# Hybrid pooling and gated-linear-attention layer on eight cores: the modulated input of later token pairs from a channel-major copy of x

### Which function is being tuned?

```python
def rmsnorm(x, gain):
    y = x * lax.rsqrt(jnp.mean(x * x, axis=-1, keepdims=True) + EPS)
    return y * gain

def hybrid_layer(x, c, ...):
    mod = jax.nn.silu(c) @ w_ada + b_ada
    shift, scale, gate = jnp.split(mod, 3, axis=-1)
    h = rmsnorm(x, g_norm) * (1.0 + scale[:, None]) + shift[:, None]
    z = h @ w_in                                   # 1024 -> 7184
    (pv, pg, q, k, v, gg, a_low, mg_pool, mg_gla) = jnp.split(z, SPLIT_POINTS, axis=-1)
    y_pool = mix(causal_multiscale_pool(pv)) * pool_scale * silu(pg)
    log_a = log_sigmoid(a_low @ w_alpha_up + b_alpha) / 16
    o = rmsnorm(gla_chunked(q, k, v, log_a), g_gla_head)
    y_gla = o * silu(gg)
    merged = sigmoid(mg_pool) * (y_pool @ w_pool_out) + sigmoid(mg_gla) * (y_gla @ w_gla_out)
    return x + gate[:, None] * (merged @ w_out)    # then rmsnorm with g_final
```

### What does the change do?

For pairs 1 to 3 the transposes go. The host also gives x channel-major (`x_t`). Four rows are staged at once, and `xs` only sums their squares. `xd` makes, for each 128 tokens, a diagonal of the inverse roots in two bf16 parts; `rb` multiplies them by a matrix of ones, so that every partition holds the roots of all 512 tokens; ScalarE copies the result to SBUF. `xr` multiplies each channel block by the roots on VectorE, four blocks at the end of the `mgg` products and four beside the first products with w_gla_out, and `xc` applies scale and shift on ScalarE into `hT`. In the head the columns `vc` wait for half a channel block at a time, and keep one block behind the adaLN products up to block 5 in place of 3.

```diff
-            at.setdefault(54 + 5 * s, []).append(("xs", p + 1, s))
-            at.setdefault(56 + 5 * s, []).append(("xm", p + 1, s))
+            at.setdefault(60 + 2 * s + 8 * (s // 4), []).append(("xs", p + 1, s))
+            at.setdefault(63 + 2 * s + 8 * (s // 4), []).append(("xd", p + 1, s))
+        at.setdefault(88, []).extend([("rb", p + 1, 0), ("rb", p + 1, 1)])
+        for k in range(4):
+            at.setdefault(90 + k, []).append(("xr", p + 1, k))
...
-        if p + 1 < NP and j % 2:
-            out.append(("xb", p + 1, j // 2))
+        if p + 1 < NP:
+            out += [("xc", p + 1, j)] + ([("xr", p + 1, 4 + j)] if j < 4 else [])
...
-        if p + 1 < NP and i % 2:
-            out.append(("xb", p + 1, 4 + i // 2))
...
-        out += [("ada", 0, j), ("mod", 0, j)] + ([("vc", 0, j - 1)] if 0 < j <= 4 else []) + ([("vc", 0, j)] if j >= 4 else [])
+        out += [("ada", 0, j), ("mod", 0, j)] + ([("vc", 0, j - 1)] if 0 < j <= 6 else []) + ([("vc", 0, j)] if j >= 6 else [])
...
-        xt = [view(r_w, 4096 * i, (D,), F32) for i in range(2)]
+        xt = [view(r_w, 4096 * i, (D,), F32) for i in range(4)]
+        xch = [view(r_w, (16384, 20480, 0, 4096)[k], (2 * T,), F32) for k in range(4)] + [view(r_qk, 4096 * k, (2 * T,), F32) for k in range(4)]
+        xraw = [view(r_w, 8192 + 2048 * k, (2, T), BF16) for k in range(8)]
+        xrb = [view(r_v, 2048 * a, (T,), F32) for a in range(2)]
...
# TensorE
-                    pe.wait_ge(S["mod"], i + 1)
                     for s in range(NACC):
+                        if s % 4 == 0:
+                            pe.wait_ge(S["mod"], 2 * i + s // 4 + 1)
...
+                elif st == "rb":
+                    pe.wait_ge(S["x_lo"], 8 * (p - 1) + 4 * i + 4)
+                    pe.matmul(bk(key), lhsT=ones[:, :], rhs=dhi[i].rearrange("p a b -> p (a b)"), start=True, stop=False)
+                    pe.matmul(bk(key), lhsT=ones[:, :], rhs=dlo[i].rearrange("p a b -> p (a b)"), start=False, stop=True).then_inc(S["rb_ps"], 1)
...
# ScalarE
+                elif st == "rb":
...
+                    act.copy(out=xrb[i], in_=bk(key)).then_inc(S["rb_sb"], 1)
+                elif st == "xc":
+                    act.wait_ge(S["x_raw"], n - 8)
+                    act.wait_ge(S["mgg_ps"], 16 * p)
+                    for a in range(2):
+                        m = act.activation(out=hT[a][:, i, :], in_=xraw[i][:, a, :], func=AF.Identity, scale=g1c[:, i:i + 1], bias=shc[:, i:i + 1])
+                    m.then_inc(S["xb_sb"], 1)
...
# VectorE
-                elif st == "xb":
...
-                    for kk in range(2):
-                        k = 2 * kp + kk
-                        m = dve.tensor_scalar(out=hT[a][:, k, :], in0=pT[:, kk, :], scalar1=g1c[:, k:k + 1], scalar2=shc[:, k:k + 1], op0=ALU.mult, op1=ALU.add)
-                    m.then_inc(S["xb_sb"], 1)
+                elif st == "xd":
...
+                    dve.tensor_scalar(out=dhi[i // 4][:, i % 4, :], in0=ident[:, :], scalar1=xrs[:, i:i + 1], scalar2=None, op0=ALU.mult).then_inc(S["x_hi"], 1)
+                    dve.wait_ge(S["x_hi"], n - 8)
+                    dve.scalar_tensor_tensor(out=dlo[i // 4][:, i % 4, :], in0=ident[:, :], scalar=xrs[:, i:i + 1], in1=dhi[i // 4][:, i % 4, :], op0=ALU.mult, op1=ALU.subtract).then_inc(S["x_lo"], 1)
+                elif st == "xr":
+                    dve.wait_ge(xc_in[i], 16 * p)
+                    dve.wait_ge(S["rb_sb"], 2 * p)
...
+                    dve.wait_ge(S["x_sq"], 8 * p + 8)
+                    for a in range(2):
+                        m = dve.tensor_tensor(out=xraw[i][:, a, :], in0=xch[i][:, a * T:(a + 1) * T], in1=xrb[a], op=ALU.mult)
+                    m.then_inc(S["x_raw"], 1)
...
# SyncE, after the last yp of a pair, after xs 0 to 5, and after o 7
-                    load_x(p + 1, 0)
-                    load_x(p + 1, 1)
+                    sp.wait_ge(S["l_out"], 6 * p + 6)
+                    for s in range(4):
+                        load_x(p + 1, s)
+                    load_channels(p + 1, 0)
+                    load_channels(p + 1, 1)
...
+                elif st == "xs" and p and i < 6:
+                    sp.wait_ge(S["x_sq"], n)
+                    if i < 4:
+                        load_x(p, i + 4)
+                    else:
+                        load_channels(p, i - 2)
+                elif st == "o" and i == 7 and p + 1 < NP:
+                    sp.wait_ge(S["o_ps"], n)
+                    for k in range(4, 8):
+                        load_channels(p + 1, k)
```

More of the change, by code:

```diff
@@ L27 @@
 COPIES = ("pv0", "pv1", "wo0", "wo1")
-PER = dict(xb=8, al=2, up=8, v=16, q=8, k=8, gg=16, pv=16, pg=16, mgp=16, wpo=16, mgg=16, wgo=16, wo=16,
+PER = dict(xb=8, rb=2, al=2, up=8, v=16, q=8, k=8, gg=16, pv=16, pg=16, mgp=16, wpo=16, mgg=16, wgo=16, wo=16,
            kt=8, sc=8, ot=8, o=8, d=8, fold=16, ga=2, ada=8)
@@ L185, in build_nc @@
     x_d = din("x", [NTOK, D])
+    xt_d = din("x_t", [NP, 8, 128, 2 * T])
     cols_d = din("cols", [128, 36])
@@ L241, in build_nc @@
         ident = sb("ident", [128, 128], BF16)
+        ones = sb("ones", [128, 128], BF16)
         trimask = sb("trimask", [128, 128], BF16)
@@ L298, in build_nc @@
         spg = [view(r_w, 18688 + 1024 * i, (T,), BF16) for i in range(4)]
-        xt = [view(r_w, 4096 * i, (D,), F32) for i in range(2)]
+        xt = [view(r_w, 4096 * i, (D,), F32) for i in range(4)]
         xn = [view(r_w, 8192 + 2048 * s, (D,), BF16) for s in range(8)]
         rows = [yo[m % NYO][:, :] if m < 8 * NP - 5 else view(r_w, 4096 * (m - 8 * NP + 5), (D,), F32) for m in range(8 * NP)]
+        xch = [view(r_w, (16384, 20480, 0, 4096)[k], (2 * T,), F32) for k in range(4)] + [view(r_qk, 4096 * k, (2 * T,), F32) for k in range(4)]
+        xraw = [view(r_w, 8192 + 2048 * k, (2, T), BF16) for k in range(8)]
+        xrb = [view(r_v, 2048 * a, (T,), F32) for a in range(2)]
+        dhi, dlo = ([tmp[2 - a][:, 256 * q:256 * (q + 1)].bitcast(BF16).rearrange("p (a b) -> p a b", a=4) for a in range(2)] for q in range(2))
         ps_bc, bg_bc = yo[0], yo[2]
@@ L308, in build_nc @@
         names = ["cols_in", "bc_in", "wal_in", "wup_in", "wal_sb", "wup_sb", "wg_in", "pool_set", "dve_set", "dve_zero", "sc", "scb", "colsum",
-                 "x_sq", "x_var", "x_rs", "x_xn", "adac", "mod", "ln", "scan", "dec", "edge",
+                 "x_sq", "x_var", "x_rs", "x_xn", "x_hi", "x_lo", "x_raw", "adac", "mod", "ln", "scan", "dec", "edge",
                  "h_in", "h_out", "l_out", "wsum", "fix", "psw", "pl", "yp", "v_act", "g_up", "s_bf", "sq", "var", "rs", "on",
@@ L323, in build_nc @@
         x_in = [es.enter_context(nc.semaphore(f"x_in{j}")) for j in range(8)]
+        xc_in = [es.enter_context(nc.semaphore(f"xc_in{j}")) for j in range(8)]
         r_in = [es.enter_context(nc.semaphore(f"r_in{j}")) for j in range(NYO + 5)]
@@ L353, in taken @@
                     eng.wait_ge(S["g_up"], n_of(old))
+                elif old[0] == "rb":
+                    eng.wait_ge(S["rb_sb"], n_of(old) - 2)
                 elif old[0] != "v":
@@ L408, in _ @@
                     if p:
-                        pe.wait_ge(S["xb_sb"], 8 * p + 4 * i + 4)
+                        pe.wait_ge(S["xb_sb"], 8 * p + 8)
                     else:
-                        pe.wait_ge(S["mod"], 8)
+                        pe.wait_ge(S["mod"], 16)
                         pe.wait_ge(S["wal_sb"], 1)
@@ L426, in _ @@
                     if p:
-                        pe.wait_ge(S["xb_sb"], 8 * p + 4 * (s // 4) + 4)
+                        pe.wait_ge(S["xb_sb"], 8 * p + 8)
                     for k in range(8):
@@ L518, in _ @@
                     act.wait_ge(x_in[i], 16 * (p + 1))
-                    act.activation(out=xn[i], in_=xt[i % 2] if p else x0[i], func=AF.Square, accum_out=xss[:, i:i + 1]).then_inc(S["x_sq"], 1)
+                    if p and i:
+                        act.wait_ge(S["x_sq"], n - 1)
+                    elif p:
+                        act.wait_ge(S["f_sq"], 8 * (p - 1))
+                    act.activation(out=junkf[:, :] if p else xn[i], in_=xt[i % 4] if p else x0[i], func=AF.Square, accum_out=xss[:, i:i + 1]).then_inc(S["x_sq"], 1)
+                elif st == "rb":
+                    act.wait_ge(S["rb_ps"], n - 2)
+                    act.wait_ge(S["d_ps"], 8 * p)
+                    act.copy(out=xrb[i], in_=bk(key)).then_inc(S["rb_sb"], 1)
[5 more added lines that the diff above has]
+                    m.then_inc(S["xb_sb"], 1)
                 elif st == "al":
@@ L522, in _ @@
                     if p:
-                        act.wait_ge(S["xb_ps"], 8 * p + 8)
+                        act.wait_ge(S["xb_sb"], 8 * p + 8)
                     act.copy(out=alT[i], in_=bk(key)).then_inc(S["al_sb"], 1)
@@ L527, in _ @@
                     act.wait_ge(S["up_ps"], n)
-                    act.wait_ge(S["xb_ps"], 8 * p + 8)
+                    if p:
```

(42 more changed lines are left out.)

### What did one profiled run look like?

The page is one execution under the profiler, slowest core; times in us unless marked ns, Lnnn a source line. Parts: engine busy times, 40 slices in busy tenths (PEclk is TensorE's granted clock), DMA queues, the critical chain, the costliest instruction groups (busy, mean ns, idle before and its releaser), DMA issues.

```text
span 1262.7 us, 22056 instructions; the slowest of 8 cores (1260.7 to 1263.0 us)
## 1 busy us (share of the span) xinstructions
PE 1221.8 (97%) x6564; PEld 598.1 (47%) x6564; DVE 612.3 (48%) x1000; ACT 491.5 (39%) x1051; POOL 346.9 (27%) x529
## 2 busy tenths in 40 slices
PE   2799999999999999999999999999999999999997
PEld 2345554454444455454444454545444444545443
DVE  5453565446573246353556326544357423635236
ACT  3063445342154445544035344453315444442302
POOL 5000344114420045221432015521341103531043
PEclk9999999999999999999999999999999999999999
DMA  9996923896479424762268634364227931383103
GB/s 209 169 184 104 179 35 68 155 192 143 98 175 222 85 36 67 133 150 86 37 165 176 191 68 68 61 158 117 68 63 187 212 91 34 68 179 73 67 1 133
DMA packets 28751, 148.56 MB, mean 118 GB/s; under 512 B 3360, under 2 KB 3616, under 8 KB 17632
## 3 DMA queue, kind: packets, MB, share of 16 engines
q0 software_dynamic: 11376, 78.12, 38.5%
q1 hardware_dynamic: 17264, 69.04, 16.4%
HBM read 204.29 MB, written 20.97 MB: 178 GB/s over the span
## 4 chain that ended last, share of the span: by engine, by line
PE 93%; DMA 4%; DVE 1%; issue 1%; POOL 0%; ACT 0%; SPq 0%; DVEq 0%; POOLq 0%; ACTq 0%
PE ps L373 68%; PE ps L470 8%; PE ps L429 8%; DMA yp<-w_ada 1%; PE ps L506 1%; PE ps L492 1%; PE ps L494 1%; PE ps L500 1%; DMA rw<-x 1%; DMA rqk<-x 1%; PE ps L398 1%; PE ps L384 1%; PE ps L447 1%; PE ps L482 1%; PE ps L422 1%
## 5 line engine op out<-in xcount | busy, mean ns | idle before, releaser
L373 PE MATMUL ps<-hT,slot 128*128 128x512 bf16 x2944 | 652.7, 379 | 2.2 <-ACT t L588 1.6
L373 PEld LDWEIGHTS ps<-hT,slot 128*128 128x128 bf16 x2944 | 285.5, 98 | 330.2 <-issue 3.5
L824 POOL DMA_DIRECT2D slot<-w_blocks x70 | 41.6, 596 | 403.9 <-PE ps L373 284.5
L470 PE MATMUL ps<-slot,t 128*128 128x512 bf16 x512 | 119.5, 379 | 0.0
L373 PE MATMUL ps<-sgg,slot 128*128 128x512 bf16 x512 | 117.0, 379 | 0.0
L373 PE MATMUL ps<-yp,slot 128*128 128x512 bf16 x512 | 113.9, 379 | 0.0
L429 PE MATMUL ps<-slot,hT 128*128 128x512 bf16 x456 | 104.9, 379 | 0.0
L900 POOL TENSOR_TENSOR t<-t,tmp 128x512 bf16<-128x512 bf16 x64 | 76.0, 1188 | 90.6 <-DVE tmp L791 90.6
L626 ACT ACTIVATE junkf<-yo 128x1024 bf16<-128x1024 f32 x27 | 28.4, 1052 | 146.2 <-DVE yo L803 146.2
L703 DVE TENSOR_TENSOR rqk<-ps,rw 128x512 bf16<-128x512 f32 x64 | 44.2, 691 | 82.6 <-PE ps L373 56.2
L770 DVE SCALAR_TENSOR_TENSOR G_f<-G_f,decay,ps 128x256 f32<-128x256 f32 x124 | 51.3, 475 | 57.0 <-PE ps L500 57.0
(11 more groups left out here) (129 smaller groups left out, 1308.9 us busy)
## 6 DMA issues: line engine op xcount, KB each, us to landing
slot<-w_blocks POOLq DMA_DIRECT2D x70, 1024.0 KB, 12.0
rw<-x SPq DMA_DIRECT2D x29, 512.0 KB, 9.1
yo<-x SPq DMA_DIRECT2D x27, 512.0 KB, 6.5
y<-yo SPq DMA_DIRECT2D x27, 512.0 KB, 5.0
slot<-wscr SPq DMA_DIRECT2D x12, 1024.0 KB, 5.3
rv<-x SPq DMA_DIRECT2D x4, 512.0 KB, 8.3
rqk<-x SPq DMA_DIRECT2D x4, 512.0 KB, 12.2
sgg<-w_ada POOLq DMA_DIRECT2D x4, 512.0 KB, 15.5
```

The costliest lines, as they stand in the source:

```text
L373: m = pe.matmul(bk(key), lhsT=slot[:, k, j * 128:(j + 1) * 128], rhs=rhs3[:, k, :], start=(k == 0), stop=(k == 7))
L470: m = pe.matmul(bk(key), lhsT=t1[s // 4][:, k, (s % 4) * 128:(s % 4 + 1) * 128], rhs=sl[:, k, :], start=(k == 0), stop=(k == 7))
L824: pool.dma_start(out=slots[num[(p, b)] % NSLOT][:, :, :].rearrange("p k n -> p (k n)"), in_=wb_d[WROW[b]]).then_inc(slot_in["cast", num[(p ...
```

### How fast was the old version?

| | before |
|---|---|
| time, median of 3 runs (lowest to highest) | 1437.06 us (1265.6 to 1521.77) |
| profiled execution, its own time | 1265.0 us |
| span in the profile, slowest core | 1263.0 us (all cores 1260.7 to 1263.0) |
| granted TensorE clock, mean of each core | 0.992 to 0.999 |

### Faster or slower?

The edit hardly moved the run time (+0.17%).

| | before | after |
|---|---|---|
| time, median of 20 runs | 1265.1 us | 1267.3 us |
| ratio after to before, 95% interval | | 1.0017 [1.001, 1.0023] |
| profiled execution, its own time | 1265.0 us | 1267.77 us |
| span, slowest core (range of the cores) | 1263.0 us (1260.7 to 1263.0) | 1266.2 us (1263.3 to 1266.2) |

In some executions the cores of a die show a lower granted clock and the time is longer: two of the first three runs of before were such, hence their median of 1437 us, and the ratio leaves them out. The changed kernel is not faster but slower, by a sixth of a per cent: within the 2% that was forecast, outside the range of 1249 to 1264 us.

A forecast was written before the change was run, and what follows sets the result against it. TensorE was taken to set the time, 93% of the chain that ended last. From 1265.0 us, 8.2 us off TensorE plus 2.5 us of head waits gives about 1254.5 us, range 1249 to 1264.

The forecast's parts named there:

- 8.2 us of TensorE's work: Pairs 1 to 3: 24 groups of eight transposes removed, 10.8 us, less 12 added 512-column matmuls, 2.6 us; net 8.2 us.
- The forecast that TensorE sets the time: Whole kernel: TensorE is 93% of the chain that ended last, so TensorE time removed is time gained.
- No waits worth a microsecond in the later pairs: Later pairs, kernel before: the chain that ended last was said to have no waits worth a microsecond there.
- The forecast of 2.5 us in the head: Head: starting columns on the first modulated half and lagging one more block saves about 2.5 of 4.6 us of waits.
- 2.1 us for each 1.7 us product, a lag of under 2 us that eight banks absorb: First w_gla_out products, four blocks: VectorE takes 2.1 us per 1.7 us product; eight banks absorb the lag, under 2 us.
- the 0.69 us for a multiply: Later pairs, off the path: 16 VectorE multiplies each near 0.69 us, about 11 us of some 300.
- The way named to the slower side: Later pairs: extra loads hold a weight block back some 12 us each, 36 us, about 1291 us; slower by over 2%: 0.04.
- ScalarE's passes were costed at 0.6 us: Later pairs, off the path: 16 ScalarE passes each near 0.6 us, about 10 us of some 300.

### Why was the prediction wrong?

The prediction was 1254.5 us, in a range of 1249 to 1264, from 1265.0; measured was 1267.3 us against 1265.1, a ratio of 1.0017 [1.001, 1.0023]. **The main cause:** the multiplies of the last four channel blocks stand beside the first products with w_gla_out, where, with two SBUF inputs each, they take turns with GpSimd's merges (the additions that make w_out's input from each w_gla_out product); VectorE falls over 4 us behind, the merges come late, and TensorE waits 8.6 us in all before the first w_out product of pairs 0 to 2. The longest wait, 5.6 us, comes with half clock, which costs the slowest core another 2.9 us (two products take 3.36 + 3.02 us in place of 2 x 1.73). Together 11.5 us; with those multiplies, and the ScalarE passes that follow them, moved to w_gla_out products 8 to 13 and nothing else altered, the time was 1256.0 us, 11.3 us less than with the change as made. The sum comes out as well: 1265.1, less 8.2 us of TensorE's work, plus 11.5 gives 1268.4 us, against 1267.3 measured.

- **The forecast that TensorE sets the time and that what it no longer does is worth its length was right.** 24 groups of eight transposes at 0.45 us less 12 long matmuls gave 8.2 us. With the late multiplies moved the kernel takes 0.9924 [0.99, 0.9948] of before, that is 6.6 to 12.6 us less; 8.2 lies inside.
- **"No waits worth a microsecond in the later pairs" overlooked one.** The profiled core of the kernel before waits 1.3 us once in pair 1 for a ScalarE result, and no core of the kernel with the late multiplies moved has this wait. It did not decide the outcome.
- **The forecast of 2.5 us in the head was wrong; it was worth nothing.** It took over half of the waits for the second modulated half of each channel block (4.6 us) as time to be had. They fell to 1.2 us, but waits for adaLN weights grew from 1.8 to 4.1 us, and the a_low projection, the first product behind the head, started at 57.08 us as against 57.09. With the head's part of the change alone the ratio is 0.9996 [0.9985, 1.0007]. A wait that goes is worth the time until the next input arrives, not its length.
- **The step that failed: for the four blocks multiplied beside the first w_gla_out products, "2.1 us for each 1.7 us product, a lag of under 2 us that eight banks absorb".** It failed three times over. First, the 0.69 us for a multiply came from operations that read one input from PSUM; with both in SBUF and a merge running, the second of each two took 1.66 us, so VectorE spent 2.8 us, not 2.1, on each product, and its lag reached over 4 us. Read from PSUM instead, the multiplies in the same place took 0.68 us, the merges of pairs 1 and 2 took 1.16 in place of 1.41, the waits of those pairs went, and the time was 1257.0 us. With the multiplies cut to 16 columns it was 1256.8. Secondly, it counted banks and stopped there. The banks did hold; but the chain goes on through the eviction and GpSimd's merge to w_out, whose first product needs the eighth merge. Only two products (3.45 us) stand between, and with the late multiplies moved the eighth merge of pair 1 ended just 1.0 us before that w_out product. Thirdly, in pair 0 VectorE also scales w_out there, another 0.68 us for each product, which was not counted: 5.6 us of waiting there and 1.5 in the others. With the multiplies at 0.68 us a wait of 1.7 us was left in pair 0 alone.
- **A sign of it stood in the trace of before.** In pair 0 the gate's scaling of w_out, a VectorE multiply with two SBUF inputs, ran beside the merges: seven of the first eight merges took 1.40 to 1.42 us there, against 1.16 in pair 1. The view of the merges' line in the kernel before (minimum, median and maximum in ns):
```profile
L900 POOL TENSOR_TENSOR t<-t,tmp x64: 1151/1159/1416, 301.2 to 1239.8; 128x512 bf16<-128x512 bf16 x64
```
- **The way named to the slower side, loads that hold a weight block back, was not what happened.** TensorE waited for no weight block in the later pairs, and with all 12.6 MB of added loads kept and the late multiplies moved the kernel ran in 1256.0 us.
- **ScalarE's passes were costed at 0.6 us and took 0.80.** The difference cost nothing: the same passes are in the kernel of 1256.0 us.

The Trainium skill, SBUF — State Buffer, section "SBUF: two separate sides", has the rule that decided this: VectorE operations with two SBUF inputs and GpSimd operations that read SBUF take the shared port pair in turns, for a whole instruction, whoever starts first. The trace agrees: a merge that starts 0.29 us after a multiply takes 1.40 in place of 1.16 us, the next multiply ends 0.56 us after the merge does (611.22 against 610.66), and even a multiply of 16 columns is held until the merge ends.

The prediction has no price for a fall of the clock. After the head the kernel before has no wait over 1.3 us on the profiled core, so none could be read there. Its head has half speed: 32 transposes behind a wait of 4.0 us take 3.57 us, 0.89 us for eight against 0.45 in pair 1. In the changed kernel the wait of 5.6 us came with 1.2 GHz on all eight cores; waits of 1.4 to 1.7 us, in this and in other kernels here, had none. The Trainium skill, TensorE: Matmul & The Clock Gate, Part 1, says that an idle TensorE is put back to 1.2 GHz; the trace agrees for the wait of 5.6 us.

What stays open: with the multiplies moved, the gain by medians is 9.0 us, 0.8 more than the sum. The wait of 1.3 us in pair 1 that is gone may be the rest, but the interval is wider than that, and it is not shown. The 2.9 us for the clock are read from the trace; no run separates the fall from the wait.

### What carries over to other kernels?

Cost an operation that moves to another engine by a row with the same kinds of operands and the same neighbours: with two SBUF inputs beside a GpSimd merge a 0.68 us multiply cost 1.66 us, with one input in PSUM 0.68. When work is placed in a stage, follow each product past its bank to the first instruction of the next stage that needs it; here 1.0 us was to spare, and a few steps later the same work was free. Before a wait is counted as a gain, look at what arrives next behind it.

### What did the runs show of the hardware that was not expected?

- A VectorE multiply with two SBUF inputs and a GpSimd merge took turns rather than both slowing in proportion: the multiply went from 0.68 to 1.66 us, the merge from 1.16 to 1.40, and a multiply of 16 columns from 0.17 to about 1.1 us (maximum 1139 ns). With one of the two inputs in PSUM neither was held (0.68 and 1.16 us).
- A wait of 5.6 us in mid-kernel came with 3.4 to 6.8 us at 1.2 GHz on every core, and its cost differed by core, 1.4 to 2.9 us; waits of 1.4 to 1.7 us had none.
- A ScalarE pass with scale and bias from SBUF columns, 512 bf16 elements, took 0.80 us, against 0.60 for one that evicts PSUM without them. By the Trainium skill, ScalarE: Activation LUTs, section "What ACT_TABLE_LOAD costs", each such column operand adds about 93 ns to 186 ns plus 0.833 ns an element, an estimate of 0.80 us; the trace agrees.
